# A fused diffusion-backbone step: which rows of an expert's weights lie on which partition

## The chip, the cores and the metric

The kernel runs as one program on one NeuronCore of a Trainium2 chip. The metric is the device time of one execution in microseconds (us). Five engines run their own instruction streams and meet only at semaphores: TensorE (PE, with its weight loads listed as PEld), VectorE (DVE), ScalarE (ACT), GpSimd (POOL) and SyncE (SP). Transfers between device memory and the on-chip memory are issued from SP's or POOL's stream and are carried by 16 DMA engines.

## The reference

One layer of a hybrid backbone for 128 context tokens and 256 latent tokens (384 in all, 1024 channels): a modulated norm, an input projection, two mixers (a Mamba-2 scan and a gated delta rule, both in both directions), an output projection, and then a mixture of experts. The change touches only the last part, which in the reference is

```
for grp in range(N_EXPERT_GROUPS):
    sl = slice(grp * EXPERTS_PER_GROUP, (grp + 1) * EXPERTS_PER_GROUP)
    a = jnp.einsum('td,edf->tef', t, lp['w_gate'][sl])
    u = jnp.einsum('td,edf->tef', t, lp['w_up'][sl])
    act = jax.nn.silu(a) * u * comb[:, sl, None]
    out = out + jnp.einsum('tef,efd->td', act, lp['w_down'][sl])
```

There are 32 experts; `w_gate` and `w_up` are 1024 x 512 each and `w_down` is 512 x 1024, all float32, so each of the 96 matrices has 2 MiB (2.097 MB). `comb` is zero except for the two experts that a token was given to. All arithmetic is in float32.

## The kernel before

The program is written by hand, engine by engine, with explicit semaphores. SP issues nearly all loads, in one order written out in its block: the parameters and the tokens, the weights of the modulation (`w_ada`), 13 column groups of the input projection (`w_in`, through the closure `load`, line 451), the output projection (`w_out`), and then the experts. `w_in` is read through `wi = w_in.rearrange("(k p) n -> p k n", p=P)`: partition p gets rows p, p+128, ..., so one load is made of 1024 separate runs of 2 KB. `w_ada` is read in runs of 8 KB.

The experts are worked off in 16 pairs. There are six weight buffers (`slots`) of 16 KB on each of 128 partitions: two in `ring_a` for the gate matrices of the pair, two in `ring_b` for up, and two in `mix` and `kv` for down (seen as `down`). `expert_load(e, s)` fills one of them. It uses "(p k) n -> p k n": partition p gets 8 consecutive rows of a gate or up matrix (p\*8 to p\*8+7), or 4 consecutive rows of a down matrix, in each case 16 KB that lie in one piece both in device memory and on the partition. A matrix product needs the same order on its other operand. The gathered token rows `xg` (128 tokens x 1024 channels) are therefore transposed through the view `xg_by`, which picks every eighth channel, and the activations `e_act` through `e_act_by`, which picks every fourth.

Before pair 0, SP issues the loads of its gates, ups and one down matrix after the output projection is done, then stores the normalised rows `h2_tok` to `h2_dram` (line 486), and issues the other down matrix after the first gather. For pairs 1 to 15 SP runs a loop: it waits until the pair before has used its gates (`gate_mm`), and issues two gate loads, then the same with `up_mm` and two up loads, then with `down_mm` and two down loads. One pair on TensorE is, in `expert_pair`:

- 32 gate and up products each (line 1014), with the pair's two experts on two halves of the output
- `turn_rows` for the next pair: 8 transposes of `xg` (line 1004), whose results DVE (line 1761) and ACT (line 1320) copy to `xg_t`
- 4 transposes of `e_act` (line 1021), copied by ACT (line 1328)
- 32 down products (line 1029), copied to `e_y` by DVE (line 1774) and ACT (line 1330)
- 12 products that spread the rows to the tokens (line 1038), each added by DVE (line 1779)

POOL gathers the next pair's 128 token rows from `h2_dram` with an indirect DMA (`gather`, line 571), as soon as `turn_rows` has read the old ones. After the last pair DVE and ACT do the last residual and norm for three blocks of tokens, and SP stores them.

A branch for experts that got more than 64 tokens follows the loop; it has its own loads (already "(k p) n") and is not entered with these inputs.

Of the kernel before, what the change touches and what calls it, by code (L numbers as in the profile page):

```python
# [5 lines left out]
P = 128  # L6
D_MODEL = 1024
KD = D_MODEL // P
# [20 lines left out]
FK = F_EXP // P  # L29
# [30 lines left out]
def hybrid_step(nc, x_t, xs_t, pos_t, params, masks, w_ada, w_in, w_out, h0_ssd, s0_dn, router, final_rows, w_gate, w_up, w_down,  # L60
# [5 lines left out]
    with ctx:  # L66
# [57 lines left out]
        ps = ctx.enter_context(nc.psum_tensor("ps", [P, 8, 512], fp32))  # L124

        def mask(name):
            return masks_sb[:, MI[name]:MI[name] + (P if name in MASKS else DN_CHUNK)]
# [32 lines left out]
        for n, (a, w) in enumerate(proj_cols):  # L160
            for b in range(w // P):
                i = len(blocks)
# [162 lines left out]
        slot_in = w_in_sem + [sem("w_ready4"), sem("w_ready5")]  # L325
# [17 lines left out]
        xg = carve(3072, D_MODEL)  # L343
        xg_t = carve(4096, KD, P)
        e_silu = carve(5120, F_EXP)
        e_act = carve(5632, F_EXP)
        xg_by, e_act_by = xg.rearrange("p (i k) -> p k i", k=KD), e_act.rearrange("p (i f) -> p f i", f=FK)
        e_act_t = carve(6144, FK, P)
        e_y = carve(6656, D_MODEL)
        sel_t = carve(7680, TOK)  # L350
# [88 lines left out]
        @block.sync  # L439
        def _(sp):  # L440
            sp.dma_start(pc[:, :], params).then_inc(pc_in, 16)
            sp.dma_start(masks_sb[:, 0:2 * P], masks[:, 0:2 * P]).then_inc(masks_in, 16)
            sp.dma_start(x0_t[:, :, 0:SEQ], x_t.rearrange("(k p) t -> p k t", p=P)).then_inc(x_in, 16)
            sp.dma_start(x0_t[:, :, SEQ:TOK], xs_t.rearrange("(k p) t -> p k t", p=P)).then_inc(x_in, 16)
            sp.dma_start(k_t[:, :, 0:DEC_SEQ], pos_t.rearrange("(k p) t -> p k t", p=P)).then_inc(x_in, 16)
            def load(i):
                src, n, slot, before = loads[i]
                if before:
                    sp.wait_ge(*before)
                dst = slots[slot][:, :, 0:n] if n else ada_rows_of(slot)  # L450
                sp.dma_start(dst, src).then_inc(slot_in[slot], 16)

            for i in range(len(loads) - 1):
                load(i)
                if i == 4:
                    sp.dma_start(masks_sb[:, 2 * P:], masks[:, 2 * P:]).then_inc(masks_in, 16)
                    sp.dma_start(w_ab[:, :, 0:N_DT], wi[:, :, DT0:DT0 + N_DT]).then_inc(wab_in, 16)
                    sp.dma_start(w_ab[:, :, N_DT:N_DT + N_AB], wi[:, :, AB0:AB0 + N_AB]).then_inc(wab_in, 16)


            for a in range(2):
                sp.wait_ge(ksqs_mm[a], 2 * NJ - 2)
            sp.dma_start(x0_t[:, :, 0:SEQ], x_t.rearrange("(k p) t -> p k t", p=P)).then_inc(x_in, 16)
            sp.dma_start(x0_t[:, :, SEQ:TOK], xs_t.rearrange("(k p) t -> p k t", p=P)).then_inc(x_in, 16)
            sp.dma_start(k_t[:, :, 0:DEC_SEQ], pos_t.rearrange("(k p) t -> p k t", p=P)).then_inc(x_in, 16)
            sp.wait_ge(states_out, 64)
            load(len(loads) - 1)

            def expert_load(e, s):

                src = (w_gate, w_gate, w_up, w_up, w_down, w_down)[s]
                e = e + s % 2
                src = src[e, :, :] if isinstance(e, int) else src[bass.ds(e, 1), :, :].rearrange("a d f -> (a d) f")
                dst = slots[s] if s < 4 else down[s]
                sp.dma_start(dst, src.rearrange("(p k) n -> p k n", p=P)).then_inc(slot_in[s], 16)

            sp.wait_ge(out_mm, KD)
            for s in range(RING):
                expert_load(0, s)
            sp.wait_ge(stat_ready, 2 + KD)  # L480
            sp.wait_ge(x_ready, 2)
            expert_load(0, 5)

            for t in range(TT):
                sp.wait_ge(h2t_ready, t + 1)
                sp.dma_start(h2_dram[t * P:(t + 1) * P, :], h2_tok[:, t, :]).then_inc(h2_stored, 16)
            sp.wait_ge(info_mm, 1)
            sp.wait_ge(xg_in, 16)
            expert_load(0, 4)
            sp.wait_ge(x1t_mm, TT)  # L490
            sp.dma_start(final_row, final_rows).then_inc(pc_in, 16)
            with sp.Fori(1, NPAIR) as i:
                for s in range(6):
                    sp.wait_ge((gate_mm, up_mm, down_mm)[s // 2], i)
                    expert_load(2 * i, s)

            with sp.If(more_than_cap(sp)):
                sp.wait_ge(down_mm, NPAIR)
                with sp.Fori(0, N_EXPERTS) as e:
                    sp.wait_ge(rest_added, e * TT + 1)  # L500
                    for n, src in enumerate((w_gate, w_up, w_down)):
                        dst = down[2] if n == 2 else slots[n]
                        sp.dma_start(dst, src[bass.ds(e, 1), :, :].rearrange("a (k p) n -> p (a k) n", p=P)).then_inc(rest_in[n], 16)
            for t in range(TT):
                sp.wait_ge(out_ready, t + 1)
                dst = outs[0] if t == 0 else outs[1][(t - 1) * P:t * P, :]
                sp.dma_start(dst, y_acc[:, t, :]).then_inc(out_stored, 16)
            sp.wait_ge(out_stored, 16 * TT)
# [79 lines left out]
        def _(pe):  # L588
# [26 lines left out]
            for k in range(KD):  # L615
                last = nc.tensor.matmul(ps[:, 1, 0:TOK], mask("ones"), v_t[:, k, :], start=(k == 0), stop=(k == KD - 1))
# [13 lines left out]
            for n, (load, c, kind, i) in enumerate(blocks):  # L630
# [6 lines left out]
                for k in range(KD):  # L637
                    if n == 0:
                        pe.wait_ge(h1_ready, k + 1)
                    for x, (w, h) in enumerate(((w_hi, h1_hi), (w_lo, h1_hi), (w_hi, h1_lo))):  # L640
                        last = nc.tensor.matmul(ps[:, 2 + n % 3, 0:ROW], w[:, k, :], h[:, k, :],  # L641
                                                start=(k == 0 and x == 0), stop=(k == KD - 1 and x == 2))
                last.then_inc(block_mm, 1)
                if n == 9:
# [3 lines left out]
                    for t in range(TT):  # L648
                        for k in range(KD):
                            at = ROW_SEGS[min(t, 1)][0] + max(t - 1, 0) * P  # L650
                            last = nc.tensor.matmul(ps[:, 5, 64 * t:64 * t + 64], h1_t[:, k, at:at + P],
                                                    w_ab[:, k, :], start=(k == 0), stop=(k == KD - 1))
# [348 lines left out]
            def turn_rows(i):  # L1001
                pe.wait_ge(xg_in, i * 16 + 16)
                for b in range(KD):
                    last = nc.tensor.transpose(ps[:, b // 4, (b % 4) * P:(b % 4 + 1) * P], xg_by[:, b, :], mask("ident"))  # L1004
                last.then_inc(xgt_mm, 1)

            def expert_pair(i, more):
                pe.wait_ge(xgt_ready, i * 2 + 2)
                for n, done_sem in ((0, gate_mm), (1, up_mm)):
                    for e in range(2):  # L1010
                        pe.wait_ge(slot_in[2 * n + e], i * 16 + 16 * (n_loads[2 * n + e] + 1))
                    for k in range(KD):
                        for e in range(2):
                            last = nc.tensor.matmul(ps[64 * e:64 * e + 64, 2 + n, :], xg_t[:, k, 64 * e:64 * e + 64], slots[2 * n + e][:, k, :],  # L1014
                                                    start=(k == 0), stop=(k == KD - 1), tile_position=(0, 64 * e))
                    last.then_inc(done_sem, 1)
                if more:
                    turn_rows(i + 1)
                pe.wait_ge(hact_ready, i + 1)
                for f in range(FK):  # L1020
                    last = nc.tensor.transpose(ps[:, 4, f * P:(f + 1) * P], e_act_by[:, f, :], mask("ident"))
                last.then_inc(at_mm, 1)
                pe.wait_ge(at_ready, i + 1)
                for e in range(2):
                    pe.wait_ge(slot_in[4 + e], i * 16 + 16 * (n_loads[4 + e] + 1))
                for n in range(2):
                    for f in range(FK):
                        for e in range(2):
                            last = nc.tensor.matmul(ps[64 * e:64 * e + 64, 5 + n, :], e_act_t[:, f, 64 * e:64 * e + 64],  # L1029
                                                    down[4 + e][:, f, n * 512:(n + 1) * 512], start=(f == 0), stop=(f == FK - 1),  # L1030
                                                    tile_position=(0, 64 * e))
                last.then_inc(down_mm, 1)

                pe.wait_ge(y_half, i * 2 + 2)
                for m in range(2 * TT):
                    t, n = m // 2, m % 2
                    pe.wait_ge(acc_added, i * 6 + m + 1)
                    nc.tensor.matmul(ps[:, (7, 4)[n], :], sel_t[:, t * P:(t + 1) * P], e_y[:, n * 512:(n + 1) * 512],  # L1038
                                     start=True, stop=True).then_inc(spread_mm, 1)
# [871 lines left out]
```

## Time and profile before

| | us |
|---|---|
| median of 3 runs | 1252.84 |
| lowest and highest of them | 1252.61, 1252.90 |
| the profiled execution | 1252.61 |
| its span in the trace | 1250.8 |
| first product of pair 0 to first transfer of the results | 750.97 to 1242.35 |

| engine | busy us | share of the span |
|---|---|---|
| PE | 1121.9 | 90% |
| PEld | 729.3 | 58% |
| DVE | 519.6 | 42% |
| ACT | 310.7 | 25% |
| POOL | 221.2 | 18% |

A view of the trace answers one question. The page has the shares over the whole span and the time line in 40 slices (31.3 us each). The chain of waits is the sequence of work that ended last. A table of windows gives busy time of each engine, the granted clock of TensorE, the mean busy share of the 16 DMA engines and what they moved, for chosen stretches. A DMA row gives size and time from issue to landing. Times of a row are counted from the start of the span.

### The profile page before, as it was taken

How to read it: one execution, taken by the hardware profiler on the slowest of the kernel's cores; microseconds unless marked ns; L12 is line 12 of the kernel's file. 1: busy time of each engine (PE TensorE's matmuls, PEld its weight loads, DVE VectorE, ACT ScalarE, POOL GpSimd, SP SyncE). 2: the span in 40 equal slices, each digit the busy share in tenths (PEclk: the TensorE clock that was granted, in tenths of full speed). 3: DMA queues.
4: the chain of work that ended last, by engine and by line, in shares of the span. 5: the costliest groups of instructions: out<-in, count | busy, mean ns of one | idle time of the engine just before them, and what ended most of it. 6: DMA issues, size and time to landing. Idle time of an engine off the chain costs nothing.

```text
span 1250.8 us, 21189 instructions
## 1 busy us (share of the span) xinstructions
PE 1121.9 (90%) x8981; PEld 729.3 (58%) x8981; DVE 519.6 (42%) x1018; ACT 310.7 (25%) x656; POOL 221.2 (18%) x179
## 2 busy tenths in 40 slices
PE   3599999998698899999999789999999999999994
PEld 1499999997455689999655583333333333333331
DVE  1776775334984366666400433222222222222225
ACT  2333334346121324454200221111111111111102
POOL 0354555341121222222000101000000000000000
PEclk9799999898896999999999659999999999999997
DMA  9631333124033410000400729999999999999991
GB/s 360 212 135 68 135 135 135 68 105 190 9 150 125 171 69 4 32 8 4 152 0 1 323 89 388 430 428 428 428 428 427 428 428 428 428 428 427 428 416 52
DMA packets 47851, 284.44 MB, mean 227 GB/s; under 512 B 4736, under 2 KB 12160, under 8 KB 32416
## 3 DMA queue, kind: packets, MB, share of 16 engines
q1 hardware_dynamic: 44528, 271.66, 53.5%
q0 software_dynamic: 3248, 11.68, 2.4%
q8 instruction: 59, 0.97, 0.3%
q14 instruction: 16, 0.13, 0.0%
HBM read 278.61 MB, written 4.72 MB: 227 GB/s over the span
## 4 chain that ended last, share of the span: by engine, by line
PE 77%; DVE 10%; DMA 9%; ACT 2%; issue 2%; SPq 0%; DVEq 0%; POOL 0%; POOLq 0%; ACTq 0%
PE ps L641 17%; PE ps L1014 13%; PE ps L1029 9%; DMA kv<-in_w_down 7%; PE ps L882 7%; PE ps L1038 6%; PE ps L808 3%; PE ps L820 2%; PE ps L817 2%; PE ps L598 2%; DVE temp L1499 1%; DVE temp L1480 1%; PE ps L711 1%; PE ps L1004 1%; PE ps L867 1%
## 5 line engine op out<-in xcount | busy, mean ns | idle before, releaser
L641 PE MATMUL ps<-h_hi,w_split 128*128 128x392 f32 x800 | 214.4, 349 | 12.4 <-DVE h_lo L1388 12.4
L641 PEld LDWEIGHTS ps<-h_hi,w_split 128*128 128x128 f32 x800 | 148.5, 190 | 16.7 <-issue 13.2
L641 PE MATMUL ps<-h_lo,w_split 128*128 128x392 f32 x400 | 137.3, 343 | 0.0
L514 POOL TENSOR_TENSOR w_split<-ring_a,w_split 128x1024 fp32r<-128x1024 f32 x46 | 110.8, 2410 | 107.3 <-ACT w_split L1107 107.3
L1029 PE MATMUL ps<-mix,temp 128*64 128x512 f32 x256 | 113.2, 595 | 13.6 <-ACT temp L1328 10.0
L1014 PE MATMUL ps<-ring_a,temp 128*64 128x512 f32 x512 | 113.4, 595 | 1.0 <-DVE temp L1761 1.0
L1029 PE MATMUL ps<-kv,temp 128*64 128x512 f32 x256 | 113.3, 595 | 0.0
L1014 PE MATMUL ps<-ring_b,temp 128*64 128x512 f32 x512 | 112.8, 592 | 0.6 <-DMA ring_b<-in_w_up 0.6
L1038 PE MATMUL ps<-temp 128*128 128x512 f32 x192 | 92.6, 618 | 13.8 <-DVE temp L1774 13.8
L1398 DVE SCALAR_TENSOR_TENSOR temp<-ps,pc,temp 128x388 f32<-128x388 f32 x136 | 84.6, 622 | 4.8
L1779 DVE TENSOR_TENSOR temp<-temp,ps 128x512 f32<-128x512 f32 x96 | 66.0, 687 | 40.3 <-PE ps L1038 40.3
L1107 ACT CAST w_split<-ring_a 128x1024 fp32r<-128x1024 f32 x46 | 48.3, 1049 | 132.4 <-PE ps L641 132.4
L1014 PEld LDWEIGHTS ps<-ring_b,temp 128*64 128x64 f32 x512 | 38.3, 137 | 72.8 <-issue 72.8
L1029 PEld LDWEIGHTS ps<-mix,temp 128*64 128x64 f32 x256 | 33.7, 137 | 79.7 <-issue 72.5
L1014 PEld LDWEIGHTS ps<-ring_a,temp 128*64 128x64 f32 x512 | 35.8, 137 | 76.1 <-issue 76.1
L641 PEld LDWEIGHTS ps<-h_lo,w_split 128*128 128x128 f32 x400 | 75.9, 190 | 0.0
L1038 PEld LDWEIGHTS ps<-temp 128*128 128x128 f32 x192 | 29.9, 188 | 77.4 <-DVE temp L1779 41.9
L548 POOL TENSOR_TENSOR temp<-bc,masks_sb 128x256 f32<-128x256 f32 x60 | 45.7, 778 | 118.7 <-DVE bc L1549 71.6
L1774 DVE COPY temp<-ps 128x512 f32<-128x512 f32 x16 | 11.1, 692 | 126.8 <-PE ps L1029 126.8
L571 POOL DMA_INDIRECT temp<-h_rows,cur_tok x16 | 18.6, 1160 | 254.9 <-PE ps L1004 254.6
L1564 DVE TENSOR_TENSOR temp<-temp,ps 128x512 f32<-128x512 f32 (+1 forms) x60 | 38.1, 634 | 53.7 <-PE ps L820 53.4
L1324 ACT ACTIVATE temp<-ps 128x512 f32<-128x512 f32 x16 | 9.6, 598 | 184.4 <-PE ps L1014 184.4
(279 smaller groups left out, 1582.8 us busy)
## 6 DMA issues: line engine op xcount, KB each, us to landing
ring_a<-in_w_gate SPq DMA_DIRECT2D x32, 2048.0 KB, 14.5
ring_b<-in_w_up SPq DMA_DIRECT2D x32, 2048.0 KB, 18.5
kv<-in_w_down SPq DMA_DIRECT2D x16, 2048.0 KB, 21.4
mix<-in_w_down SPq DMA_DIRECT2D x16, 2048.0 KB, 16.5
ring_a<-in_w_in SPq DMA_DIRECT2D x11, 2048.0 KB, 7.7
ring_a<-in_w_ada SPq DMA_DIRECT2D x6, 2048.0 KB, 10.1
ring_b<-in_w_ada SPq DMA_DIRECT2D x6, 2048.0 KB, 18.4
ring_a<-in_w_out SPq DMA_DIRECT2D x2, 2048.0 KB, 14.3
```

The costliest lines, as they stand in the source:

```text
L514: nc.gpsimd.tensor_tensor(w_split[:, n % 4, 1, :, :], slots[slot_of[load]][:, :, c:c + P], w_split[:, n % 4, 0, :, :].bitcast(fp32), ALU.s ...
L548: nc.gpsimd.tensor_tensor(dn_off[a][lev % 2], dn_m[a], mask(f"lev{par}_{LEVELS[lev]}").unsqueeze(1).to_broadcast([P, 4, DN_CHUNK]), ALU.mu ...
L641: last = nc.tensor.matmul(ps[:, 2 + n % 3, 0:ROW], w[:, k, :], h[:, k, :], start=(k == 0 and x == 0), stop=(k == KD - 1 and x == 2))
L808: last = nc.tensor.matmul(A[rows, h, :], off[rows, h, :], mask("eye")[rows, :] if lev == 0 else d[rows, h, :], start=True, stop=True, tile ...
L882: last = nc.tensor.matmul(ps[:, 4 + b % 4, 0:TOK], slots[slot_of[load]][:, k % KD, (b % 4) * P:(b % 4 + 1) * P], mix[:, k, :], start=(k == ...
L1014: last = nc.tensor.matmul(ps[64 * e:64 * e + 64, 2 + n, :], xg_t[:, k, 64 * e:64 * e + 64], slots[2 * n + e][:, k, :], start=(k == 0), sto ...
L1029: last = nc.tensor.matmul(ps[64 * e:64 * e + 64, 5 + n, :], e_act_t[:, f, 64 * e:64 * e + 64], down[4 + e][:, f, n * 512:(n + 1) * 512], s ...
L1038: nc.tensor.matmul(ps[:, (7, 4)[n], :], sel_t[:, t * P:(t + 1) * P], e_y[:, n * 512:(n + 1) * 512], start=True, stop=True).then_inc(spread ...
L1107: nc.scalar.copy(w_split[:, n % 4, 0, :, :], slots[slot_of[load]][:, :, c:c + P]).then_inc(hi_ready, 1)
L1398: ins = V.scalar_tensor_tensor(c_acc, row[:, j:j + W5], col("conv_w", CONV_W * i + j), c_acc, ALU.mult, ALU.add)
L1564: V.tensor_tensor(dn_dd[a][g][:, at:512], dn_dd[a][g][:, at:512], ps[:, a, at:512], ALU.subtract).then_inc(d_ready[a], 1)
L1779: V.tensor_tensor(a, a, ps[:, (7, 4)[n], :], ALU.add).then_inc(acc_added, 1)
```

## The change

The expert matrices are laid on the partitions in the order in which `w_in` is: partition p gets rows p, p+128, and so on. The two views that picked every eighth or every fourth column go away, and the transposes read 128 neighbouring columns. Nothing else is touched: the same loads, of the same size, in the same order, into the same buffers, with the same waits.

```diff
@@ buffers
         e_act = carve(5632, F_EXP)
-        xg_by, e_act_by = xg.rearrange("p (i k) -> p k i", k=KD), e_act.rearrange("p (i f) -> p f i", f=FK)
         e_act_t = carve(6144, FK, P)
@@ SP, expert_load
                 dst = slots[s] if s < 4 else down[s]
-                sp.dma_start(dst, src.rearrange("(p k) n -> p k n", p=P)).then_inc(slot_in[s], 16)
+                sp.dma_start(dst, src.rearrange("(k p) n -> p k n", p=P)).then_inc(slot_in[s], 16)
@@ PE, turn_rows
                 for b in range(KD):
-                    last = nc.tensor.transpose(ps[:, b // 4, (b % 4) * P:(b % 4 + 1) * P], xg_by[:, b, :], mask("ident"))
+                    last = nc.tensor.transpose(ps[:, b // 4, (b % 4) * P:(b % 4 + 1) * P], xg[:, b * P:(b + 1) * P], mask("ident"))
@@ PE, expert_pair
                 for f in range(FK):
-                    last = nc.tensor.transpose(ps[:, 4, f * P:(f + 1) * P], e_act_by[:, f, :], mask("ident"))
+                    last = nc.tensor.transpose(ps[:, 4, f * P:(f + 1) * P], e_act[:, f * P:(f + 1) * P], mask("ident"))
```

After it a gate or up load is made of 1024 runs of 2 KB instead of 128 of 16 KB, and a down load of 512 runs of 4 KB.

## Rows read from the trace of the kernel before

**Rows 1.** The page's 40 slices of 31.3 us: DMA busy in tenths, and GB/s.

```profile
DMA  9631333124033410000400729999999999999991
GB/s 360 212 135 68 135 135 135 68 105 190 9 150 125 171 69 4 32 8 4 152 0 1 323 89 388 430 428 428 428 428 427 428 428 428 428 428 427 428 416 52
```

**Rows 2.** Chain of waits (start us, us, what): down products of pairs 2, 10, 11, 14, 15.

```profile
827.89 7.11 PE ps L1029 x32
...
1069.36 7.11 PE ps L1029 x32
1076.91 22.58 DMA kv<-in_w_down
1099.54 7.11 PE ps L1029 x32
...
1191.49 7.11 PE ps L1029 x32
...
1221.39 7.11 PE ps L1029 x32
```

**Rows 3.** Windows: us, busy of PE, PEld, DVE, ACT, POOL, PEclk, DMA share, GB/s.

```profile
1193.00:1217.00 24.00, 23.13 (x94) 7.52 (x92) 5.23 (x8) 1.18 (x2) 0.00 (x0) 1.00 1.00 427
800.00:1100.00 300.00, 282.82 (x1194) 101.13 (x1192) 66.74 (x100) 36.40 (x50) 11.46 (x20) 1.00 1.01 428
```

**Rows 4.** SP's issues (start us, us) of the second down load, for pairs 2 and 15.

```profile
805.23 0.38 SPq L475 DMA_DIRECT2D kv<-in_w_down  x1
...
1199.05 0.38 SPq L475 DMA_DIRECT2D kv<-in_w_down  x1
```

**Rows 5.** DMA issues: the same two loads, us from issue to landing.

```profile
kv<-in_w_down SPq DMA_DIRECT2D x1, 2048.0 KB, 18.3
...
kv<-in_w_down SPq DMA_DIRECT2D x1, 2048.0 KB, 21.7
```

**Rows 6.** Windows inside w_in loads (runs of 2 KB), last row w_ada (8 KB).

```profile
87.00:90.00 3.00, 3.00 (x18) 3.00 (x17) 1.96 (x4) 0.51 (x1) 1.75 (x1) 1.00 1.05 408
144.00:147.00 3.00, 3.00 (x19) 3.00 (x18) 1.92 (x3) 0.72 (x1) 1.54 (x1) 1.00 1.05 410
43.00:47.00 4.00, 0.00 (x0) 0.00 (x0) 4.00 (x3) 0.36 (x2) 3.77 (x2) 0.50 1.05 402
...
366.00:377.00 11.00, 8.01 (x66) 5.11 (x67) 10.83 (x34) 2.40 (x4) 2.34 (x1) 0.85 1.01 427
```

**Rows 7.** DMA view of the window 87:90 us.

```profile
DMA packets 598, 1.22 MB, mean 408 GB/s; under 512 B 0, under 2 KB 0, under 8 KB 598
```

**Rows 8.** Windows inside w_out loads (2 KB): alone, and beside POOL's transfers of 4 KB runs.

```profile
440.00:442.00 2.00, 1.75 (x60) 1.67 (x58) 1.80 (x4) 0.74 (x2) 0.00 (x0) 1.00 1.07 411
419.00:424.00 5.00, 3.20 (x44) 2.67 (x46) 4.16 (x14) 0.00 (x0) 3.39 (x4) 0.76 1.04 394
```

**Rows 9.** DMA queue of POOL in 1100:1130 us (packets, MB, share): one gather.

```profile
q0 software_dynamic: 144, 0.52, 4.3%
```

**Rows 10.** Time line, TensorE in pair 12; in brackets what the products waited for.

```profile
1120.50 7.09 PE L1014 MATMUL ps<-ring_b,temp 128*64 128x512 f32 x32 [0.20 <-DMA ring_b<-in_w_up]
...
1130.19 0.64 PE L1029 MATMUL ps<-mix,temp 128*64 128x512 f32 x1 [0.91 <-DMA kv<-in_w_down]
```

**Rows 11.** Weight loads of transposes (ns min/median/max): L1004 reads every eighth column, L674 neighbours.

```profile
L1004 PEld LDWEIGHTS ps<-masks_sb,temp x128: 186/193/208, 748.8 to 1189.6; 128*128 128x128 f32 x128
...
L674 PEld LDWEIGHTS ps<-masks_sb,x_ssd x24: 139/141/231, 290.3 to 297.0; 128*128 128x128 f32 x24
```

**Rows 12.** SP's time line near the start: an issue that took long.

```profile
10.35 19.06 SPq L456 DMA_DIRECT2D masks_sb<-in_masks  x1
```

**Rows 13.** Before pair 0: the load of 696.3 us, SP's three stores, POOL's first copy.

```profile
kv<-in_w_down SPq DMA_DIRECT2D x1, 2048.0 KB, 27.6
...
715.55 6.59 SPq L486 DMA_DIRECT2D h_rows<-temp  x3
...
743.43 0.18 POOL L576 COPY cur_tok<-slot_tok 128x1 uint32<-128x1 uint32 x1 [40.48 <-DVE slot_tok L1754]
```

## The prediction

> **What bounds the kernel now.** I read the 40 slices first. From about 750 us to 1220 us the DMA engines are busy without a break and move 428 GB/s in nearly every slice [rows 1]. Before that the transfers come in bursts. So the change, which alters how 96 loads are cut, falls into the one stage where the DMA engines have no idle time. Then I read the chain of waits, to see whether TensorE or the transfers set the pace there. Up to pair 10 the chain stays on TensorE: the down products start at 827.89 in pair 2 and at 1069.36 in pair 10, so a pair takes (1069.36 - 827.89) / 8 = 30.18 us. From pair 11 to 14 the chain runs through the down load in `kv`, and a pair takes (1191.49 - 1099.54) / 3 = 30.65 us [rows 2].
>
> The bytes explain the second number. A pair needs six matrices of 2.097 MB, 12.58 MB, and a gather of 0.52 MB [rows 9], together 13.11 MB. At the 428 GB/s of [rows 3] that is 30.6 us. The transfers thus need 0.47 us more for each pair than TensorE. This was hidden at first by a lead. The second down load of pair 2 was issued at 805.23 and landed 18.3 us later, at 823.5, while its products began at 827.89: a lead of 4.4 us. That of pair 15 was issued at 1199.05 and landed 21.7 us later, at 1220.75, and its products began at 1221.39: 0.64 us [rows 2, 4, 5]. The reader should see two limits that stand only 1.5% apart, with the transfers already the slower one.
>
> In pair 12 the up products waited 0.20 us for their load, and the down products began right with the landing of theirs, 9.69 us later [rows 10]. Two down loads at 428 GB/s take 9.80 us, so both waits are one wait, seen at two places.
>
> **Part 1: gate and up loads, from runs of 16 KB to runs of 2 KB.** After pair 0 there are 30 gate and 30 up loads, four to a pair: 8.39 MB. What 2 KB runs cost is in the trace, since `w_in` is read in just this way. In the middle of such loads, with the engines busy throughout, the rate is 408 and 410 GB/s [rows 6]. The packets there are 1.22 MB / 598 = 2.04 KB, so this is the form that the change makes [rows 7]. A `w_out` load, also in 2 KB runs, has 411 [rows 8]. The spans with 8 KB and 16 KB runs have 427 [rows 3, 6]. I take 409.3 against 428. Four loads take 8.39 / 0.4093 = 20.50 us in place of 8.39 / 0.428 = 19.60: +0.90 us for each pair.
>
> Bounds: at best 411 against 427, which is 20.41 - 19.65 = +0.77. At worst the 402 of the window at 43 us, which has a few smaller packets in it, against 428: 20.87 - 19.60 = +1.27.
>
> **Part 2: down loads, from 16 KB to 4 KB.** No row shows a long load in 4 KB runs, so it is bounded by its neighbours: as fast as 8 KB (427, +0) or as slow as 2 KB (409.3, 4.194 / 0.4093 - 4.194 / 0.428 = +0.45). Between them I take a fixed cost for each packet. One of 16 engines spends 16 x 2048 / 409.3 = 80.1 ns on a packet of 2 KB and 16 x 16384 / 428 = 612.5 ns on one of 16 KB. The line through both has 38.0 ns a KB and 4.0 ns for the packet. A packet of 4 KB then takes 156 ns, which is 420 GB/s: 9.99 us against 9.80, +0.19 us for each pair.
>
> **Part 3: the gathers beside smaller packets.** Nothing in them changes, but they share the engines with packets of another size. Beside POOL's 4 KB runs a 2 KB load showed 394 GB/s in total, 4% under the 411 of a load alone [rows 8]. If a gather's 4 KB packets alternate with 2 KB ones, its 0.52 MB mix with 0.26 MB of loads: 0.78 / 0.394 - 0.78 / 0.411 = 0.08 us for each pair. If it is spread over 2 MB of traffic, 0.2 us. The 16 KB form has such a cost too, inside its 428, so I take 0 and keep 0.2 as the upper end. Should a gather land sooner, nothing gains: its rows wait for TensorE to come to line 1004.
>
> **The rule beside the rows.** The Trainium skill, "DMA: Bandwidth & Descriptors", section "Why small descriptors are slow (HBM only)", says that each packet costs about three extra cycles on a bus that moves 32 bytes in one. By that, 2 KB is 64 + 3 cycles against 8 x 64 + 3 for 16 KB, a ratio of 1.041; the rows have 428 / 409.3 = 1.046, so the trace agrees closely. As an estimate from the page, gates and ups would cost +0.80, downs +0.17, and the sum below would be 15 x 0.97 - 0.6 = +14.0 us.
>
> **Part 4: the transposes.** A weight load in the strided form takes 193 ns, in a plain one 141 [rows 11]. For 8 transposes of line 1004 and 4 of line 1021 the whole difference is 12 x 0.052 = 0.6 us for each pair at most. Most of it lies under the transposes' own products. It would be worth something if TensorE set the pace, but after parts 1 and 2 the transfers set it from the first pairs on, and what TensorE saves turns into waiting for the down load. I take 0. In pair 0 there is a plain gain of at most 8 x 0.05 = 0.4 us, since the first `turn_rows` is on the chain; it makes the loads of pair 1 start that much earlier. I take 0 there too, and count it in the low end.
>
> **Part 5: SP's queue.** A load now has 1024 or 512 runs to describe in place of 128. An issue can hold SP for long when much is outstanding: 19.06 us at the start, behind the modulation's loads and one of `w_in` [rows 12]. In the pair loop nothing but further expert loads stands behind it, and they can't start before the ones ahead are through anyway. Before pair 0 there is something behind it: SP's three stores of the normalised rows, issued from 715.55. The last load ahead of them landed at 696.3 + 27.6 = 723.9. By parts 1 and 2 the five loads take about 1.2 us more. The stores have 1.57 MB, 4 us at such rates, so they would be done some 1.2 us later, about 729, and POOL starts the first gather only at 743.43, when the slots are ready [rows 13]. This cover is 15 us. If SP were held until all five had landed, the stores would end near 731, still covered. Cost 0.
>
> **The sum.** For each of 15 pairs +0.90 + 0.19 = +1.09 us of transfer. The DMA engines have no gap between pair 1 and the last landing, so it all adds up: 15 x 1.09 = +16.3 us for the last landing, at 1237.1. The down products of pair 15 had waited 0.64 us on something else, so they move by 16.3 - 0.6 = +15.7 us. TensorE is ready for them earlier: in the last pair it needs 1221.39 - 1191.49 = 29.9 us from the down products of pair 14, while the transfers need 20.50 + 9.99 = 30.5. Everything behind stays as it is. The profiled execution, 1250.8 us of span in 1252.61, becomes 1266.5 in 1268.3, and the median, which is 0.2 us above that execution, 1268.5.
>
> **The rivals.**
>
> - *Not slower: the run length doesn't matter in a long stream.* The 408 to 411 GB/s come from single loads of 5 us. If the shortfall belonged to the start and end of a load, a stream would keep 428. Then the last landing stays, and the gain is at most the 0.64 us of lead plus the 0.4 us in pair 0: 1252 to 1253. Against it: the windows were put inside the loads, and inside `w_ada` and expert loads the same view has 427. It decides from a loss under (2.5 + 0.64) / 15 = 0.21 us for each pair, that is 2 KB runs at 8.39 / (19.60 + 0.21) = 423 GB/s or more. Chance 5%.
> - *Faster.* With free transfers TensorE would come to the down products of pair 14 at 827.89 + 12 x 30.18 = 1190.05, 1.4 us earlier than before [rows 2]. More than that and the 0.4 us of pair 0 is not to be had. Chance of over 0.2% faster: 1%.
> - *Clearly slower than my sum: the mixed stream.* If gathers and stores next to 2 KB packets hold the stream to about 402, the 4 KB runs go no better than the 2 KB ones and the gather costs its 0.2, a pair takes 1.27 + 0.45 + 0.2 = 1.92 more, the sum is 28.8 - 0.6 = +28 us: 1281. The 394 of [rows 8] speaks for it, the 411 next to it against. Chance 15%.
> - *Much slower: the stride in device memory.* Partition p now reads rows that are 128 rows apart: 256 KB for gates and ups, 512 KB for downs, a power of two for every engine at once. `w_out` is read with steps of 128 x 4 KB = 512 KB and shows 411, as `w_in` does, whose step is no power of two. So nothing here supports it. If the stream fell to 350 GB/s, a pair would take 12.58 / 0.35 - 29.4 = 6.5 us more and the time would be about 1350. Chance 3%. [...]
>
> **How the numbers follow.** My forecast holds with 76%. Its own range is 15 x 0.77 - 0.64 - 0.4 = +10.5 (1263) to 15 x (1.1 + 0.3) - 0.64 = +20.4 (1273). For 8 in 10 it must take in most of the mixed stream: 1262 to 1281. I put the point at 1268.5. A measurement of this kernel tells about 0.2%, 2.5 us, from no change. Faster 1%, within 5%, slower 94%.
>
> **What would show it.** In the changed profile the window 800:1100 should have 411 to 414 GB/s with the DMA share still 1.0 or above. The pair period should be 31.7 us from about pair 4 on, where the lead of 4.4 us, less 1.6 us a pair, is used up. The chain should run through `kv<-in_w_down` in ten or more pairs in place of four, and pair 0 should start within 1 us of 750.97. `kv<-in_w_down` should land near 23 us after its issue. The weight loads of line 1004 should fall towards 141 ns. I am wrong if the rate in that window is above 424 or under 400, if a gap opens between transfers, or if pair 0 starts late.

## The result: 3.2% slower, more than twice the loss that was forecast

The changed kernel takes 1292.06 us (median of 4, 1289.53 to 1297.36) against 1252.87 us for the kernel before. The ratio is 1.0322 with a 95% interval of 1.0300 to 1.0343. The forecast was 1268.5, with a range up to 1281. The direction was right, the size was not: +39.2 us instead of +15.7.

The profiled execution has a span of 1290.3 us, 39.5 more than before. The 40 slices show where they went. The expert stage is again one unbroken stretch of full DMA engines, at 395 GB/s where [rows 1] had 428.

```profile
DMA  9533333134061500004004579999999999999991
GB/s 365 191 131 100 106 122 131 66 135 159 1 261 50 186 3 3 36 3 144 5 1 146 228 265 395 395 395 395 395 395 395 394 395 395 395 395 395 395 394 56
```

The windows of the changed kernel split it by packet size (columns as in [rows 3]). A stretch of gate and up loads runs at 387 GB/s, a stretch of down loads at 410, the mean is 395.

```profile
1003.00:1016.00 13.00, 12.13 (x44) 3.93 (x42) 4.82 (x7) 1.87 (x2) 0.00 (x0) 1.00 1.05 387
1018.00:1027.00 9.00, 7.42 (x28) 2.95 (x30) 0.00 (x0) 0.00 (x0) 0.00 (x0) 0.81 1.03 410
800.00:1100.00 300.00, 263.20 (x1094) 93.96 (x1092) 60.08 (x90) 32.69 (x45) 10.28 (x18) 0.99 1.04 395
```

The chain of waits (start us, us, what) answers to [rows 2]. It leaves TensorE at 799 us, in pair 1, and then runs through the up loads in 13 pairs. Twelve pairs lie between the up products at 820.35 and those at 1218.79, (1218.79 - 820.35) / 12 = 33.20 us each, against 30.65 before. That is the pair's 13.11 MB at 395 GB/s.

```profile
799.30 20.91 DMA ring_b<-in_w_up
820.35 7.10 PE ps L1013 x32
827.47 2.91 SPq L474
830.48 22.92 DMA ring_b<-in_w_up
853.53 7.10 PE ps L1013 x32
...
1199.12 19.54 DMA ring_b<-in_w_up
1218.79 7.10 PE ps L1013 x32
...
1241.81 18.92 DMA kv<-in_w_down
1260.87 7.10 PE ps L1028 x32
```

SP's queue (start us, us, issue) shows something that [rows 4] had not: the issues themselves hold SP, 5.24 us in the first down load, behind two up loads of 1024 runs, 2.54 us in the second, behind a load of 512, and 11.56 us in the two up loads together.

```profile
1059.90 11.56 SPq L474 DMA_DIRECT2D ring_b<-in_w_up  x2
1071.55 5.24 SPq L474 DMA_DIRECT2D mix<-in_w_down  x1
1076.89 2.54 SPq L474 DMA_DIRECT2D kv<-in_w_down  x1
```

The transposes' weight loads did what was said of them: 141 ns where [rows 11] had 193.

```profile
L1003 PEld LDWEIGHTS ps<-masks_sb,temp x128: 138/141/147, 750.0 to 1226.5; 128*128 128x128 f32 x128
```

Multiplied out with the rates now seen, gates and ups take 8.39 / 0.387 - 19.60 = 2.08 us more for each pair and downs 4.19 / 0.410 - 9.80 = 0.43. That is 15 x 2.51 - 0.64 = +37.0 us. In this execution pair 0 also began 1.1 us later (752.07 against 750.97). SP's first expert issue already stood 1.15 us later, at 695.16 against 694.01, so this lies ahead of the stage that was changed. So 38 of the 39.5 us are accounted for. The question was why 2 KB runs go at 387 here and at 408 to 410 in [rows 6].

### The profile page after: what moved, and what is told of

The parts are those of the page before. It is cut to its first block, busy times and chain, and to the rows that moved or that the text cites. A ratio compares the mean times of both kernels' runs of the same rounds, so it can differ in the third digit from the quotient of the medians.

```text
span 1290.3 us, 21189 instructions
## 1 busy us (share of the span) xinstructions
PE 1130.5 (88%) x8981; PEld 733.1 (57%) x8981; DVE 519.8 (40%) x1018; ACT 310.2 (24%) x656; POOL 220.5 (17%) x179
## 4 chain that ended last, share of the span: by engine, by line
PE 57%; DMA 25%; DVE 8%; SPq 6%; ACT 2%; issue 1%; DVEq 0%; POOL 0%; POOLq 0%; ACTq 0%
DMA ring_b<-in_w_up 21%; PE ps L640 17%; PE ps L1013 10%; PE ps L881 6%; SPq L474 6%; PE ps L807 3%; PE ps L819 2%; PE ps L816 2%; DMA ring_b<-in_w_ada 2%; DMA kv<-in_w_down 1%; PE ps L710 1%; PE ps L597 1%; PE ps L1028 1%; PE ps L730 1%; DVE temp L1498 1%
## 5 line engine op out<-in xcount | busy, mean ns | idle before, releaser
L1013 PE MATMUL ps<-ring_b,temp 128*64 128x512 f32 x512 | 118.4, 616 | 26.1 <-DMA ring_b<-in_w_up 26.1
L1013 PEld LDWEIGHTS ps<-ring_b,temp 128*64 128x64 f32 x512 | 43.3, 141 | 100.8 <-issue 100.8
L1769 DVE SCALAR_TENSOR_TENSOR temp<-temp,silu_c,ps 128x512 f32<-128x512 f32 x16 | 12.0, 747 | 137.2 <-PE ps L1013 137.2
```

## The experiments

Each kernel was timed beside the kernel before on the same chip; the ratio is to that one.

**Which part costs what.** `gateup_2k` changes gates and ups only, `down_4k` the downs only, each with its own transposes (that part of the edit is not printed, here and below). The line of `gateup_2k`:

```diff
-                sp.dma_start(dst, src.rearrange("(k p) n -> p k n", p=P)).then_inc(slot_in[s], 16)
+                sp.dma_start(dst, src.rearrange("(k p) n -> p k n" if s < 4 else "(p k) n -> p k n", p=P)).then_inc(slot_in[s], 16)
```

> Only the gates and ups are read in 2 KB runs, the downs stay at 16 KB. The changed kernel moved 387 GB/s in stretches of 2 KB packets and 410 in stretches of 4 KB. Theory RATE (each run length has a steady rate of its own, 387 for 2 KB): a pair takes 8.39 / 0.387 + 9.80 + gather, 2.1 us more than before, 15 x 2.1 - 0.6 = +31 us, about 1284. Theory MIX (the loss comes from 2 KB and 4 KB loads following each other): half or less of the 39 us, under 1273. In both the chain of waits runs through the expert loads from pair 2 or 3 on.

> Only the downs are read in 4 KB runs, gates and ups stay at 16 KB. RATE: 4.19 / 0.410 in place of 9.80, +0.43 us a pair, 15 x 0.43 - 0.6 = +6 us, about 1259. My line through the packet costs of the kernel before said +0.19 a pair, +2 us, 1255. SP should hardly be held in its issues, as 512 runs are half of what a gate load had.

Measured: `gateup_2k` 1284.83 us (before: 1254.46; ratio 1.0236, 1.0209 to 1.0262), `down_4k` 1262.01 us (1.0060, 1.0040 to 1.0081). RATE had said 1284 and 1259, and MIX, which wanted under 1273, falls: the two losses, 30.4 and 7.6 us, add up to 38 of 39 us, so nothing clear of the noise of some 3 us comes from their mixing. The 2 KB stretch has 387 GB/s also with 16 KB downs around it (second row), and it has it as soon as it follows them (first row: the 16 KB packets end at about 1023 us). A pause of 10 us from small packets, without idle engines, brings nothing back.

```profile
1024.00:1028.00 4.00, 3.15 (x19) 1.69 (x19) 1.29 (x2) 1.17 (x2) 0.96 (x1) 1.00 1.05 387
1036.00:1044.00 8.00, 8.00 (x29) 2.68 (x30) 3.49 (x6) 0.00 (x0) 0.00 (x0) 1.00 1.05 387
```

**Steps in device memory, or packets.** `near_2k` keeps each partition's own 16 KB piece, but reads its even and its odd rows in two transfers. The issue (the transposes in the same order of rows and the waits for two transfers are not printed):

```diff
+                if s < 4:
+                    for x in range(2):
+                        sp.dma_start(dst[:, 4 * x:4 * x + 4, :], src.rearrange("(p a b) n -> p a b n", p=P, b=2)[:, :, x, :]).then_inc(slot_in[s], 16)
```

> Gates and ups in 2 KB runs, but partition p keeps its own 16 KB piece of device memory: each load is two transfers, one with the even rows of the piece and one with the odd ones, so a step is 4 KB in place of 256 KB. Packets are as many and as small as in gateup_2k. Theory STRIDE (the steps of 256 KB in device memory cost the last 5%): the stretch of 2 KB packets comes back to 409 GB/s or more and the time to at most 1267. Theory PACKETS (their number or the queue that they make): 387 GB/s and the time of gateup_2k within 3 us, about 1284.

Measured: 1285.43 us, ratio 1.0236 (1.0207 to 1.0264), the same as `gateup_2k`, and the same rate in the window. STRIDE falls. So does any cost of the number of transfers, which is twice as high here.

```profile
1000.00:1012.00 12.00, 11.13 (x40) 3.53 (x38) 4.81 (x7) 1.87 (x2) 0.18 (x1) 1.00 1.05 387
```

**SP's held queue.** `after_two_loads` is the changed kernel with SP's loop written out, and a wait before each issue until the load two before it has landed:

```diff
-                with sp.Fori(1, NPAIR) as i:
+                for i in range(1, NPAIR):
                     for s in range(6):
                         sp.wait_ge((gate_mm, up_mm, down_mm)[s // 2], i)
+                        sp.wait_ge(slot_in[(s + 4) % 6], i * 16 + 16 * (n_loads[(s + 4) % 6] + int(s >= 2)))
```

> The changed kernel, but SP issues a load of pairs 1 to 15 only when the load two before it has landed, so at most two are outstanding (up to 2048 runs), and SP's loop is written out. Theory QUEUE (the rate falls from 409 to 387 when many runs stand in the queue and SP is held in its issues): the window 800:1100 rises from 395 towards 405 or more, SP's issues take under 1 us, and the time falls to about 1280 or less; if two loads are already too many, as a pair of w_out loads suggests (410 in the first, 387 in the second), only part of that. Theories RATE and STRIDE: 395 GB/s and 1292 as before this edit, within 3 us.

Measured: 1294.67 us, ratio 1.0314 (1.0288 to 1.0340), like the changed kernel. Every issue now takes 0.37 us, so SP is never held, and the rate of 2 KB packets is 388. The holding is a sign of a full queue and costs nothing. QUEUE falls in this form.

```profile
1002.00:1016.00 14.00, 13.13 (x48) 4.25 (x46) 4.81 (x7) 1.87 (x2) 0.18 (x1) 1.00 1.05 388
```

`after_halves_held` was to try the stricter form. Its issue (the loop written out and TensorE's waits are not printed):

```diff
+                h = (KD if s < 4 else FK) // 2
+                for x in range(2):
+                    if more is not None and x:
+                        q = (s + 5) % 6
+                        sp.wait_ge(slot_in[q], more * 32 + 16 * n_loads[q] + (32 if s else 0))
+                    sp.dma_start(dst[:, x * h:(x + 1) * h, :], src[:, x * h:(x + 1) * h, :]).then_inc(slot_in[s], 16)
```

> The changed kernel, each expert load cut into two transfers of half the rows, the second of which SP issues only when the load before has landed, so at most one and a half loads (1536 runs) are outstanding, often one. QUEUE in its stricter form (more than about 1024 outstanding runs slow the engines): the stretch of 2 KB packets rises to about 409, the window 800:1100 to over 400, the time falls below 1285. MAKER and PACKET: 387 within 3, and the time 1292 or more, since short gaps between transfers may open.

Measured: 1357.38 us, ratio 1.0763 (1.0711 to 1.0815). It got clearly worse, as it would from gaps between transfers, but the only profile is of an execution of 2273 us, where the other four took 1343 to 1361, so its rates can't be used. Inconclusive; the windows inside the `w_in` loads, further down, answer the question.

**A limit on making runs, or a cost of each packet.** `gateup_1k` cuts each gate and up load of the changed kernel into column halves (first edit). `after_two_queues` issues the ups from ACT, and SP leaves them out (second edit, ACT's part).

```diff
+                if s < 4:
+                    for x in range(2):
+                        sp.dma_start(dst[:, :, x * 256:(x + 1) * 256], src[:, :, x * 256:(x + 1) * 256]).then_inc(slot_in[s], 16)
```

> The changed kernel with each gate and up load cut into a left and a right half of its columns, so 2048 runs of 1 KB. Theory MAKER (the queue's maker of runs can bring out only about 189 runs a microsecond, which is 387 GB/s at 2 KB, and 4 KB isn't touched by it): 189 x 1 KB = 194 GB/s in these stretches, 8.39 / 0.194 = 43 us for gates and ups of a pair, over 50 us a pair, 1292 + 15 x 21.6 = about 1615. Theory PACKET (each packet costs the 16 engines a fixed time): the x_t and xs_t loads of the kernel before showed 305 GB/s at 1 KB, so 27.5 us, 1292 + 15 x 5.8 = about 1380.

```diff
@@ ACT, expert_pair, after the copy to e_act_t
+                if more:
+                    act.wait_ge(up_mm, i + 1)
+                    for x in (2, 3):
+                        expert_load_on(act, 2 * i + 2, x)
```

> The changed kernel with the up loads of pairs 1 to 15 issued from ACT's own DMA queue, after its copy of the transposed activations, so two queues make runs at the same time. MAKER: where both queues have work the 2 KB stretch rises from 387 to 409 GB/s or more and the window 800:1100 from 395 to 405 or more, time about 1280 or less, unless ACT is held so long that TensorE waits for it. PACKET: 387 and 395 stay, 1292 within 3 us.

Measured: `gateup_1k` 1326.63 us, ratio 1.0575 (1.0554 to 1.0597). Its 1 KB stretches run at 348 GB/s, which is 5180 packets in 15 us or 345 a microsecond. A maker that stops at 189 is ruled out. My PACKET number (1380) was far off too: it came from a window of 305 GB/s at the start of short loads. A measured stream gives 8.39 / 0.348 = 24.1 us, 2.4 more than at 2 KB, 15 x 2.4 = +36 us over the changed kernel, where +34.6 was measured (33 if each is first set against the kernel before on its own chip).

```profile
1019.00:1034.00 15.00, 13.13 (x46) 4.08 (x44) 5.24 (x8) 2.47 (x3) 0.02 (x1) 1.00 1.10 348
DMA packets 5180, 5.22 MB, mean 348 GB/s; under 512 B 79, under 2 KB 5180, under 8 KB 5180
```

`after_two_queues` took 1328.72 us, ratio 1.0590 (1.0571 to 1.0610). Where both queues had work the rate was 398 GB/s, with 2 KB and 4 KB packets in the mix, so between 387 and 410; as many packets of 4 KB as of 2 KB at these two rates would give 401. The time was lost elsewhere. ACT comes to its issue only after its copy for line 1020, so the ups start late and the engines run empty, which the second row shows. It says little about MAKER by itself.

```profile
1000.00:1008.00 8.00, 1.09 (x6) 0.14 (x2) 0.42 (x1) 0.60 (x1) 0.00 (x0) 0.78 1.03 398
1017.00:1021.00 4.00, 3.32 (x20) 1.58 (x16) 1.44 (x2) 1.17 (x2) 0.48 (x1) 1.00 0.20 73
```

**The law over the sizes.** `gateup_4k` and `gateup_8k` keep the downs at 16 KB and group 2 or 4 neighbouring rows on a partition (BB is 2 or 4).

```diff
+                if s < 4:
+                    dst, src = dst.rearrange("p (a b) n -> p a b n", b=BB), src.rearrange("(a p b) n -> p a b n", p=P, b=BB)
```

> The kernel before, gates and ups in 4 KB runs (four groups of two neighbouring rows on a partition), downs at 16 KB. Both theories: 410 GB/s in these stretches, 8.39 / 0.410 = 20.5 against 19.6, +0.85 us a pair, 15 x 0.85 - 0.6 = +12 us, 1265. The line of my prediction gives 420 and +5 us. Transposes then read in steps of two columns.

> The kernel before with gates and ups in 8 KB runs (two groups of four neighbouring rows on a partition). The steady stretches of 1, 2, 4 and 16 KB packets (348, 387, 406 to 410, 427 GB/s) lie on one line: an engine takes 37.7 ns for each KB and 9.5 ns more for each packet. By it 8 KB gives 16 x 8192 / (301.6 + 9.5) = 421 GB/s in these stretches, +0.3 us a pair, 15 x 0.3 - 0.6 = +4 us, about 1257 or 0.3% above the kernel before. If 8 KB is already as good as 16 KB, as the w_ada loads of the kernel before suggest (427), the time is that of before within 0.15%.

Measured: `gateup_4k` 1269.07 us (before: 1254.21), ratio 1.0115 (1.0098 to 1.0132), +14.9 us where +12 was expected and my line gave +5. `gateup_8k` 1257.38 us (before: 1252.85), ratio 1.0034 (1.0023 to 1.0046), +4.5 where the law said +4. Their windows, the first inside a stretch of 4 KB packets, the second inside one of 8 KB packets, the third in the same kernel over the same 300 us as in [rows 3]:

```profile
1016.00:1034.00 18.00, 16.64 (x62) 5.42 (x64) 4.82 (x7) 2.06 (x3) 0.95 (x2) 1.00 1.02 409
```

```profile
1019.00:1029.00 10.00, 10.00 (x36) 3.21 (x36) 4.12 (x6) 0.40 (x1) 0.00 (x0) 1.00 1.01 421
800.00:1100.00 300.00, 281.41 (x1180) 101.55 (x1178) 65.31 (x98) 34.86 (x48) 10.49 (x19) 1.00 1.01 424
```

The line of the fourth column was laid through the rows of 1, 2, 4 and 16 KB before the kernel with 8 KB was measured, so the row of 8 KB is a test of it.

| run length | GB/s in a stream | ns of one engine for a packet | 37.7 ns x KB + 9.5 ns | kernel |
|---|---|---|---|---|
| 1 KB | 348 | 47.1 | 47.2 | gateup_1k |
| 2 KB | 387 | 84.7 | 84.9 | changed |
| 4 KB | 409 | 160 | 160.3 | gateup_4k |
| 8 KB | 421 | 311 | 311.1 | gateup_8k |
| 16 KB | 427 | 614 | 612.7 | before |

**Why the loads of w_in were faster.** `after_one_load` lets each load go only when the one before has landed (as `after_two_loads`, with the slot before in place of the one two before). `gateup_from_w_in` leaves the expert matrices out: gates and ups fetch columns of `w_in`.

> The changed kernel, where SP issues each load of pairs 1 to 15 only when the load before it has landed, so the engines run dry for about 2 us between loads. Theory IDLE (packets are cheaper for the first 1000 to 2000 of them after the engines ran dry, 409 GB/s at 2 KB, and dearer in an unbroken stream, 387): inside each 2 KB load the plateau is 405 to 412 again. If the dearer state comes from the place in the program or from the expert matrices themselves, it stays at 387. The time gets worse either way: six loads of 5.1 + 2 us make 43 us a pair, about 1252 + 15 x 12 = 1430.

```diff
+                if s < 4:
+                    c = 512 * ((2 * e + s) % 12)
+                    src = wi[:, :, c:c + 512]
```

> The changed kernel, but the gate and up loads fetch column groups of w_in in place of the expert matrices, so the outputs of the experts aren't those of the reference. Runs of 2 KB as before this edit, but neighbouring rows lie 25.9 KB apart, as in the loads whose 408 to 410 GB/s my prediction used. Theory ADDRESS (w_in's spread over device memory made its loads fast, the expert matrices' powers of two make theirs slow): 405 to 410 GB/s in the stretches of 2 KB packets, a pair 1.2 us shorter, about 1274. Theory STREAM (w_in's loads were fast only because each came alone, to engines that had run dry): 387 GB/s in these stretches and 1292 within 3 us.

Measured: `gateup_from_w_in` 1291.86 us, ratio 1.0293 (1.0273 to 1.0313). With the very address pattern of the fast loads the stream has 387 GB/s:

```profile
1003.00:1016.00 13.00, 12.13 (x42) 3.79 (x40) 4.82 (x7) 1.87 (x2) 0.00 (x0) 1.00 1.05 387
```

ADDRESS falls and STREAM stands. `after_one_load` took 1573.01 us, far more than I had said, since a load took 8.8 us from issue to landing and not 7.1. In the middle of its gate and up loads eight windows of 2.5 us have 389 to 403 GB/s, 398 in the mean; the same 2.5 us taken the same way in four `w_in` loads of the kernel before have 402 to 405. In the 2 KB stretches of the changed kernel every window of 2.5 us lies between 384 and 391. Three of the eight:

```profile
1033.90:1036.40 2.50, 2.50 (x6) 0.81 (x6) 1.93 (x3) 0.00 (x0) 0.00 (x0) 1.00 1.04 402
1051.60:1054.10 2.50, 0.00 (x0) 0.00 (x0) 0.00 (x0) 0.00 (x0) 0.00 (x0) 0.50 1.03 395
1094.20:1096.70 2.50, 2.50 (x14) 1.00 (x12) 0.00 (x0) 0.00 (x0) 0.00 (x0) 1.00 1.04 403
```

The packets say it more sharply. The time that one occupied its engine (DMA share x 16 engines x window / packets) is 1.047 x 16 x 3000 / 598 = 84.0 ns in the window 87:90 of the kernel before, 85.6 in the mean of the eight, and 1.053 x 16 x 8000 / 1530 = 88.1 in the stream of `gateup_2k` (the window 1036:1044). So engines that ran dry for some 2 us move 2 KB packets faster again, though not at the 405 to 412 that theory IDLE had named. TensorE's work makes no difference of this size: it stood still in the second row and was busy throughout in the other two. The changed kernel shows the same turn at its first pairs: 396 GB/s right after idle engines, 387 from about 774 us on, and then for 450 us.

```profile
763.00:766.00 3.00, 3.00 (x16) 0.91 (x11) 0.00 (x0) 0.00 (x0) 0.00 (x0) 1.00 1.04 396
777.00:784.00 7.00, 7.00 (x22) 2.22 (x22) 4.12 (x6) 0.55 (x1) 0.00 (x0) 1.00 1.05 387
```

The kernel before shows the turn too, and earlier. The windows of [rows 6] end just short of it: the same two `w_in` loads, each alone in the queue, have 389 and 385 GB/s in the next microsecond, some 5 us after their first packets.

```profile
90.00:91.00 1.00, 1.00 (x7) 1.00 (x7) 0.93 (x3) 1.00 (x3) 0.38 (x1) 1.00 1.05 389
147.00:148.00 1.00, 1.00 (x7) 1.00 (x6) 0.96 (x2) 0.85 (x3) 0.59 (x1) 1.00 1.04 385
```

So the lower rate needs neither a second load in the queue, which answers the stricter form of QUEUE, nor a fixed time: it came after some 5 us in `w_in` loads and after 14 in the first pairs of the changed kernel, and the gate and up loads of `after_one_load` ended without it. What inside the engines or the memory makes the first packets cheaper, and for how long, stays open. So does the longer landing, 8.8 us in `after_one_load` against 7.7 for a `w_in` load; there the steps in device memory may play a part that the stream doesn't show.

No experiment beat the kernel before. It has the longest runs that the buffers allow.

## Why the prediction was wrong

- **What bounds the kernel.** Right. The transfers were the slower of two close limits, every added microsecond of transfer came through, and the kernels with longer and shorter runs moved by 15 times their added transfer time less the lead.
- **Part 1, the step that failed.** "I take 409.3 against 428" was read from single loads of about 5 us and used for a stream of 460 us. The stream has 387: +2.08 us for each pair where I had +0.90, and outside my upper bound of +1.27. This term alone is 15 x 1.18 = 17.7 of the 23.5 us that were missing. I had three windows from loads that each met idle engines; all shared the same flaw, and their agreement proved nothing. The two in `w_in` loads also ended just before the rate fell to 389 and 385. The trace of before held more warnings. The first window lies in the second of two `w_out` loads, the second in a `w_out` load that came fourth in an unbroken series, the third is that one without its first microsecond:

```profile
424.00:427.00 3.00, 3.00 (x94) 3.00 (x90) 0.68 (x1) 0.74 (x2) 1.42 (x2) 0.83 1.04 384
606.00:610.00 4.00, 4.00 (x21) 2.43 (x18) 3.96 (x7) 1.06 (x1) 0.00 (x0) 1.00 1.06 388
607.00:610.00 3.00, 3.00 (x10) 1.73 (x10) 3.00 (x6) 1.06 (x1) 0.00 (x0) 1.00 1.05 387
```

I had left the second out, because 181 of its 854 packets are under 2 KB. In the third only 11 of 573 are, in the first none.
- **Part 2.** The way was right, a fixed cost for each packet, but the line went through the 409.3 of the short loads and gave 4.0 ns. The stream has 9.5 ns. The downs cost +0.43 for each pair, not +0.19, still inside the bound of +0.45. This is 3.6 us more. The 427 for 8 KB, my other support, came from `w_ada` loads that met idle engines too: the stretch in `gateup_8k` has 421.
- **Part 3.** Little is left for the gathers' company: parts 1 and 2 at the measured rates and the later start of pair 0 already explain 38 of 39.5 us. The rest is 0.09 us for each pair, about the 0.08 that I had worked out and put at 0; no run takes it alone. The 394 GB/s beside POOL's transfers [rows 8], for which I blamed the mixture, lies six to ten microseconds after idle engines, where 2 KB loads were on their way to 387 in any case: the window 424:427 behind it, without such transfers, has 384.
- **The rule beside the rows.** The Trainium skill's three bus cycles for each packet ("DMA: Bandwidth & Descriptors", "Why small descriptors are slow (HBM only)") make 2 KB slower than 16 KB by 1.041. The short loads agree (1.046), the stream doesn't: 427 / 387 = 1.103. The measurement decides. That rule and rows agreed made me sure of the wrong one.
- **Part 4.** Right. The transposes' weight loads fell to 141 ns. In pair 0, where they are on the chain, the eight of `turn_rows` took 1.09 us in place of 1.15. No run changes them alone, so the 0 rests on the sum.
- **Part 5.** Right in the result: SP was held for 5 us at a time, and taking that away (`after_two_loads`) changed nothing. Before pair 0 the stores were issued at 716.70 in place of 715.55, later by no more than the 1.15 us by which the first expert load was late already.
- **The rivals.** The mixed stream, at 15%, with its 402 GB/s and 1281 us, came nearest in size and had the wrong cause. "Much slower", by the stride, is refuted for the stream by `near_2k` and `gateup_from_w_in`. The sign for the rival "not slower" that I named, whether a stream differs from single loads, was the right question; I asked it in one direction only.
- **The signs.** The window had 395 GB/s in place of 411 to 414. The chain went through the ups, not the downs, because at 387 GB/s the ups land 23 us after the down loads of the pair before, 2 us after TensorE is done with the gates.

## What to carry to other kernels

Where DMA engines are the limit, the length of the contiguous runs is a term of the sum: here a packet costs an engine about 37.7 ns for each KB and 9.5 ns on top, and 8 KB, 4 KB and 2 KB runs for the gates and ups of all pairs measured 4.5, 15 and 30 us more than 16 KB runs. Let the largest contiguous piece go to one partition and put the permutation into the other operand's view, where it cost some 0.05 us of TensorE for each eight transposes and the transfers set the pace. Take the rate for a long stream from a long stream, and ask of each window how long the engines had been busy before it, and what the next microsecond shows.

## What the runs showed that was not expected

- Packets of 2 KB go faster for a while when a load meets idle engines, at 408 to 411 GB/s in the middle of loads of the kernel before, 396 in the first pairs of the changed kernel and 398 in `after_one_load`, and at 387 in a stream. The turn came some 5 to 14 us after the first packets. Neither fewer outstanding loads nor other addresses nor 16 KB loads in between change the 387; only idle time did.
- SP's queue takes about two loads of 1024 runs: of the first five, issued from 695.16 us, two took under 0.6 us each to issue and the third 4.68. In the loop the first down load mostly holds SP for 5.24 us and the second for 2.54, about the time in which the engines work off 1024 and 512 runs. The data are not slowed by it.
- 1 KB runs still move 348 GB/s in a stream, better than the 305 of the short `xs_t` and `pos_t` loads in the kernel before. So not every short load is faster than the stream, and why these are slower stays open.
